# A down projection turned round: stationary weights, rows turned by VectorE, scattered in quarters

## The chip, the cores and the metric

The program runs on one core of one Trainium2 chip. The metric is the device time of one execution in microseconds (us). Before the change the median of three runs is 1775.67 us (1775.62 to 1776.62). One more execution was profiled, and every row below is from it: 1775.76 us as a run, with a span of 1773.8 us from its first to its last instruction.

## The reference, cut to what matters

Two layers of an encoder over 512 tokens of width 1024. Each has a mixer (Fourier and attention in layer 0, spatial gating in layer 1), then a mixture of experts: 64 experts of width 256, of which each token takes 8, and one shared expert.

```python
def moe_ffn(x, ...):
    ...
    hb = jax.nn.silu(xb @ w_gate[e]) * (xb @ w_up[e])     # rows of the tokens of expert e
    return (hb @ w_down[e]) * rw[:, None]                 # scaled by the routing weight
    ...
    routed = jax.ops.segment_sum(yb.reshape(P, D), row_tok, num_segments=T + 1)[:T]
    shared = (jax.nn.silu(xt @ sh_gate) * (xt @ sh_up)) @ sh_down
    return (routed + shared).reshape(B, S, D)

x = layer_norm(DEEPNORM_ALPHA * x + ffn, ...)
```

All is float32. 512 tokens with 8 experts each are 4096 rows a layer, 64 an expert on average. An expert's three matrices are 1 MB each and are used by nothing else, so 192 MB of weights pass through the core in each layer's experts.

## The kernel before, in words

Each expert has NB = 96 slots for rows. A table (`slot_table`, made for four experts at a time) says which token sits in which slot; an expert with more than 96 tokens would be finished by `overflow`, which does nothing on these inputs beyond its tests. An empty slot's index lies outside the destination and its row is dropped.

The experts run one after the other on five engines, each with its own instruction stream and semaphores between them. For expert n:

- SP loads weights (`load_experts`, L506): `ring` has four slots. Gate and up of expert n are loaded into the slot of expert n-4 when that expert's up matmuls are done (L517), the down weights of n-1 when the down matmuls of n-5 are done (L520). SP issues in order.
- POOL gathers token rows (`gather`, L1543): a copy of the slot's index list, then three indirect DMAs, each of 128 pieces of 1 KB (32 slots times the four quarters of a row). VectorE turns them in 32x32 blocks into `xgT` (`turn_tokens`, L1327), two experts ahead of their use.
- TensorE (`gate_up`, L682): weights stationary, the 96 tokens moving, 64 columns of weights into each half of the PSUM partitions, so two halves run side by side. A float32 matmul shows as two instructions in the trace. ScalarE applies silu, VectorE multiplies into `hT`.
- TensorE, one expert later (`down`, L693): `hT` stationary (96 slots), the down weights moving in 512 columns, so that a row of the output is a partition. `expert_step` (L707) issues gate/up of n and then down of n-1.
- ScalarE and VectorE (`half_out`, L984 and L1333) each scale one half of the rows by the routing weight `w_slot` into one of two buffers `ysb`.
- POOL scatters (`scatter`, L1562): it copies the index list, waits for both halves and for the landing of the scatter before, then one indirect DMA adds the 96 rows of 4 KB to `acc` in DRAM. The wait is there since two adds to one token's row in flight together would lose one.

In POOL's stream the gather of expert n+4 stands before the scatter of n. In VectorE's step the order is: the product `hT`, `turn_tokens`, the slot table of the next four experts (in every fourth step), `choose` (which slots a token of a later expert has), `half_out`. On TensorE the slot table's matmuls (`pick_table`, `place_table`) stand ahead of every fourth step.

After the last expert TensorE does the shared down projection (`shared_down`, L673), VectorE adds it to the residual (`add_shared`, L1319), ScalarE loads the sum from DRAM when all scatters have landed (L1014 to L1016), and VectorE adds it tile by tile (`sum_ready`, L1175) ahead of the layer norm. `acc` is zeroed at the start by POOL (L1600 to L1604).

## Time and profile before

| | |
|---|---|
| median of three runs | 1775.67 us |
| the profiled execution as a run / its span | 1775.76 / 1773.8 us |
| TensorE matmuls (PE) busy | 1700.6 us, 96% |
| weight loads of TensorE (PEld) | 1154.6 us, 65% |
| VectorE (DVE) / ScalarE (ACT) / GpSimd (POOL) busy | 635.9 / 243.6 / 654.7 us |
| moved by DMA | 527.38 MB, 297 GB/s over the span |
| mean granted TensorE clock | 0.986 of full speed |

PE and PEld run side by side. The 16 DMA engines are shared by all queues: q1 is SP's, q10 ScalarE's, q0 the software queue that POOL's DMAs go through. A queue's share is the time of its packets as a share of 16 engines' span. The experts of layer 0 run from about 267 to 877 us, those of layer 1 from about 1128 to 1734 us; between them lie the layer norms and the mixer of layer 1.

### The profile page before, as it was taken

What the parts mean: (1) busy time and instruction counts of PE and PEld (TensorE: products, weight loads), DVE (VectorE), ACT (ScalarE), POOL (GpSimd) and SP (SyncE); (2) the same over time, 40 slices, a digit from 0 to 9 for tenths busy, and PEclk for the clock granted to TensorE, in tenths of its full rate; (3) what the DMA queues carried; (4) which work ended last, traced back from release to release, by engine and by line L of the source; (5) the groups of instructions that cost most, each with busy time, mean ns of one, the idle gap of its engine ahead of it and who ended that gap; (6) DMA issues with size and microseconds to landing.
All of it is one profiled execution on the core that took longest, in us unless ns stands there. A gap on an engine that the chain in (4) does not pass through costs nothing.

```text
span 1773.8 us, 47940 instructions
## 1 busy us (share of the span) xinstructions
PE 1700.6 (96%) x19932; PEld 1154.6 (65%) x19933; DVE 635.9 (36%) x1294; ACT 243.6 (14%) x457; POOL 654.7 (37%) x794
## 2 busy tenths in 40 slices
PE   6999999999999999999979999999999999999994
PEld 4576467777776777777634456676777777777771
DVE  4645363332322233332264054523333233233226
ACT  0046110101110011011013012011011011011010
POOL 0200025455545555545200000545545555555440
PEclk9999999999999999999989999999999999999997
DMA  7450049999999999999572125599999999999963
GB/s 304 117 173 1 36 187 368 386 391 387 389 392 383 364 387 387 387 392 387 155 256 95 48 107 202 220 393 390 391 386 391 375 389 388 391 387 387 390 228 105
DMA packets 106725, 527.38 MB, mean 297 GB/s; under 512 B 20720, under 2 KB 23416, under 8 KB 56736
## 3 DMA queue, kind: packets, MB, share of 16 engines
q1 hardware_dynamic: 65808, 435.58, 60.4%
q0 software_dynamic: 35488, 76.62, 16.9%
q10 hardware_dynamic: 5360, 14.20, 2.2%
q8 instruction: 52, 0.85, 0.2%
q14 instruction: 17, 0.14, 0.0%
HBM read 498.25 MB, written 61.60 MB: 316 GB/s over the span
## 4 chain that ended last, share of the span: by engine, by line
PE 89%; DMA 5%; DVE 4%; issue 1%; ACTq 0%; POOL 0%; ACT 0%; DVEq 0%; POOLq 0%; SPq 0%
PE ps L560 87%; DMA sum<-work 3%; DMA xperm<-tokens,work 2%; PE ps L836 1%; PE ps L575 1%; DVE xres L1143 1%; DMA lnp<-in_ln_in_b 0%; DVE work L1247 0%; DVE work L1132 0%; DVE xres L1179 0%; DVE xres L1146 0%; DVE work L1338 0%; POOL xperm L1554 0%; PE ps L802 0%; DVE work L1330 0%
## 5 line engine op out<-in xcount | busy, mean ns | idle before, releaser
L560 PEld LDWEIGHTS ps<-work,ring 128*64 128x64 f32 x16384 | 684.0, 139 | 88.1 <-issue 84.2
L560 PE MATMUL ps<-work,ring 128*64 128x96 f32 x16384 | 708.0, 247 | 2.3 <-DVE work L1347 1.2
L560 PE MATMUL ps<-ring,work 128*96 128x512 f32 (+1 forms) x1152 | 525.1, 601 | 0.2 <-issue 0.2
L1554 POOL DMA_INDIRECT xperm<-tokens,work x384 | 395.0, 1029 | 188.6 <-POOL work L1549 106.7
L560 PEld LDWEIGHTS ps<-ring,work 128*96 128x96 f32 (+1 forms) x1152 | 180.7, 166 | 249.9 <-issue 234.5
L1575 POOL DMA_INDIRECT sum<-work x128 | 189.7, 1482 | 415.3 <-DMA sum<-work 254.4
L1347 DVE TENSOR_TENSOR work<-work,ps 128x192 f32<-128x192 f32 x128 | 45.3, 354 | 591.3 <-PE ps L560 435.7
L989 ACT ACTIVATE work<-ps,work 96x512 f32<-96x512 f32 x128 | 87.5, 684 | 767.0 <-PE ps L560 760.2
L1330 DVE STREAM_TRANSPOSE work<-xperm 128x768 f32<-128x768 f32 x128 | 124.7, 975 | 122.1 <-DMA xperm<-tokens,work 121.6
L560 PE MATMUL ps<-ring,xT 128*128 128x512 f32 (+1 forms) x384 | 154.4, 561 | 0.0
L1538 POOL DMA_DIRECT2D tokens<-xperm x8 | 4.4, 552 | 380.8 <-ACT xperm L951 380.8
L560 PE MATMUL ps<-xT,ring 128*128 128x512 f32 (+3 forms) x384 | 142.2, 528 | 0.0
L1338 DVE TENSOR_SCALAR work<-ps,work 96x512 f32<-96x512 f32 x128 | 95.0, 742 | 129.5 <-PE ps L560 129.5
L560 PEld LDWEIGHTS ps<-ring,xT 128*128 128x128 f32 x384 | 73.0, 192 | 75.7 <-issue 74.2
L560 PEld LDWEIGHTS ps<-xT,ring 128*128 128x128 f32 x384 | 71.5, 195 | 64.4 <-issue 59.6
L1549 POOL COPY work<-work 128x3 int32 (+1 forms) x128 | 87.7, 685 | 50.3 <-DVE work L1260 50.2
L560 PE MATMUL ps<-work 128*96 (+5 forms) x928 | 79.4, 255 | 13.4 <-DVE work L1247 10.2
L997 ACT ACTIVATE work<-ps 128x192 f32<-128x192 f32 x128 | 42.4, 331 | 359.0 <-PE ps L560 352.3
L560 PEld LDWEIGHTS ps<-work 128*96 128x96 bf16 (+3 forms) x928 | 62.8, 139 | 39.7 <-issue 34.5
L1247 DVE TENSOR_TENSOR work<-work,consts 128x384 bf16<-128x384 f32 x128 | 66.9, 531 | 0.1
L575 PE MATMUL ps<-consts,xres 128*128 128x128 f32 x128 | 20.4, 311 | 27.8 <-DVE xres L1146 27.8
L575 PEld LDWEIGHTS ps<-consts,xres 128*128 128x128 f32 x128 | 18.8, 197 | 33.5 <-issue 20.8
(132 smaller groups left out, 680.9 us busy)
## 6 DMA issues: line engine op xcount, KB each, us to landing
ring<-in_exp_w_gate SPq DMA_DIRECT2D x128, 1024.0 KB
ring<-in_exp_w_up SPq DMA_DIRECT2D x128, 1024.0 KB
ring<-in_exp_w_down SPq DMA_DIRECT2D x128, 1024.0 KB, 13.2
xperm<-tokens,work POOLq DMA_INDIRECT x384
ring<-in_o_w_in SPq DMA_DIRECT2D x8, 768.0 KB
sum<-work POOLq DMA_DIRECT2D x8, 512.0 KB, 9.7
tokens<-xperm POOLq DMA_DIRECT2D x8, 512.0 KB, 2.9
xperm<-sum ACTq DMA_DIRECT2D x8, 512.0 KB, 6.2
```

The lines of the kernel that those rows point to most:

```text
L560: return nc.tensor.matmul(o, lhsT, rhs, start=first, stop=last)
L575: ins = nc.tensor.transpose(ps[:, 4 + (2 * tt + hf) % 4, k * P:(k + 1) * P], xres[:, tt, j::NK], ident)
L836: ins = nc.tensor.transpose(ps[:, 4 + h, c * P:(c + 1) * P], probs[:, m % 2, h, c * P:(c + 1) * P], ident)
L989: nc.scalar.activation(ysb[0:NB, b, 512:1024], ps[0:NB, bank, :], ACT.Copy, scale=w_slot[0:NB, bass.ds(m, 1)]).then_inc(y_act, 1)
L997: nc.scalar.activation(sil[:, b, :], ps[:, 2, 0:FC * NB], ACT.Silu).then_inc(silu_done, 1)
L1247: nc.vector.tensor_tensor(pick[:, b, :, :], bc(rankm[:, :, bass.ds(e, 1)], [P, NT, NB]), bc(iota.unsqueeze(1), [P, NT, NB]), ALU.is_equal) ...
L1330: nc.vector.transpose(xgT[:, b, :, :].rearrange("p j (k s) -> p k j s", s=32), xg[:, u, :, :].rearrange("p k (j f) -> p k j f", f=32)).the ...
L1338: nc.vector.tensor_scalar(ysb[0:NB, b, 0:512], ps[0:NB, bank, :], w_slot[0:NB, bass.ds(m, 1)], None, ALU.mult)\
L1347: nc.vector.tensor_tensor(hT[:, b, :, :], sil[:, b, :].rearrange("p (c s) -> p c s", c=FC), ps[:, 3, 0:FC * NB].rearrange("p (c s) -> p c ...
L1549: pool.tensor_copy(idx4_cur[:, BLOCKS * u:BLOCKS * (u + 1)], idx4_tab[:, bass.ds(n * BLOCKS, BLOCKS)]).then_inc(idx_cp, 1)
L1554: pool.indirect_dma_start(out=xg[:, u, k, :], out_offset=None, in_=xs[l].rearrange("t (a c) -> (t a) c", a=4), in_offset=bass.IndirectOffs ...
L1575: pool.indirect_dma_start(out=acc[l], out_offset=bass.IndirectOffsetOnAxis(ap=idx_cur[0:NB, u:u + 1], axis=0), in_=ysb[0:NB, b, :], in_off ...
```

## The change

The down projection takes the form of gate/up: 64 columns of the down weights are stationary, `hT` moves, and the output has the model's columns on the partitions and the 96 slots along the row. VectorE turns it back in 32x32 blocks, in two halves, which puts quarter q of slot 32k+s on partition 32q+s, 256 columns for each k. ScalarE scales these by a weight that now must stand on every quarter's partition, so the weights are spread over the partitions by four small matmuls a quad (`spread_weights`). The rows are scattered as three indirect DMAs of 128 pieces of 1 KB, with the same index list as the gather's, so the table's index columns are no longer made (three columns of `tab` in place of six). Even experts add to one sum in DRAM, odd ones to another; a scatter no longer waits for the one before, but for the one two before it, by way of the buffer. ScalarE makes the copies of the index lists that POOL made. At the end of a layer the even sum is loaded first and added between the shared additions, the odd sum goes through a slot of `ring`.

```diff
@@ TensorE: down
                     if not first:
                         pe.wait_ge(y_dve, n + base)
-                        pe.wait_ge(y_act, n + base)
-                    for hf in range(2):
+                    for j in range(NK):
                         for c in range(FC):
-                            ins = mm(ps[0:NB, bank + hf, :], hT[:, u % 2, c, :], d[:, c, hf * 512:(hf + 1) * 512],
-                                     c == 0, c == FC - 1)
+                            for half in range(2):
+                                ins = mm(ps[64 * half:64 * half + 64, bank + j // 4, (j % 4) * NB:(j % 4 + 1) * NB],
+                                         d[:, c, 512 * half + j:512 * half + 512:NK], hT[:, u % 2, c, :], c == 0, c == FC - 1)
+                        if j == 3:
+                            ins.then_inc(down_half, 1)
                     ins.then_inc(down_mm, 1)
...
+                def spread_weights(q):
+
+                    pe.wait_ge(pi_mid, 3 * q + (l * 3 * QUADS + 3))
+                    for k in range(4):
+                        ins = mm(ps[32 * k:32 * k + 32, 7, 408:408 + 4 * BLOCKS], mine32[0:NB, :], pi_spread[0:NB, :], True, True)
+                    ins.then_inc(spread_mm, 1)
...
                     for u in range(SLOTS):
                         expert_step(q * SLOTS + u, u)
+                        if u == 1:
+                            spread_weights(q + 1)
@@ ScalarE
+                def rows_out(m, b, first):
+
+                    act.wait_ge(y_dve, m + (base + 1))
                     if not first:
-                        act.wait_ge(scattered[b], (m - b) * 8 + 16 * (l * E // 2))
-                    nc.scalar.activation(ysb[0:NB, b, 512:1024], ps[0:NB, bank, :], ACT.Copy,
-                                         scale=w_slot[0:NB, bass.ds(m, 1)]).then_inc(y_act, 1)
+                        act.wait_ge(scattered[b], (m - b) * 8 * BLOCKS + 16 * BLOCKS * (l * E // 2))
+                    nc.scalar.activation(idx_cur[:, BLOCKS * b:BLOCKS * (b + 1)], idx4_tab[:, bass.ds(m * BLOCKS, BLOCKS)], ACT.Copy)
+                    for k in range(BLOCKS):
+                        ins = nc.scalar.activation(ysb[:, b, k, :], yrows[:, b, k, :], ACT.Copy,
+                                                   scale=w_slot[:, bass.ds(m * BLOCKS + k, 1)])
+                    ins.then_inc(y_act, 1)
+
+                def gather_index(n, u):
+
+                    nc.scalar.activation(idx4_cur[:, BLOCKS * u:BLOCKS * (u + 1)], idx4_tab[:, bass.ds(n * BLOCKS, BLOCKS)], ACT.Copy)\
+                        .then_inc(idx_cp, 1)
...
+                rows_out(E - 1, 1, False)
+
+                act.wait_ge(scattered[0], 16 * BLOCKS * (l + 1) * E // 2)
+                for tt in range(NT):
+                    act.dma_start(xperm[:, tt, :], acc[l][0][tt * P:(tt + 1) * P, :]).then_inc(tile_in[tt], 16)
                 overflow_act(act, l)
 
                 act.wait_ge(acc_ready, l + 1)
                 for tt in range(NT):
-                    act.dma_start(xperm[:, tt, :], acc[l][tt * P:(tt + 1) * P, :]).then_inc(acc_in[tt], 16)
+                    act.dma_start(odd_sum(l, tt), acc[l][1][tt * P:(tt + 1) * P, :]).then_inc(acc_in[tt], 16)
@@ VectorE
+                def turn_rows(m, b, first, bank=4):
+
                     if not first:
-                        dve.wait_ge(scattered[b], (m - b) * 8 + 16 * (l * E // 2))
-                    nc.vector.tensor_scalar(ysb[0:NB, b, 0:512], ps[0:NB, bank, :], w_slot[0:NB, bass.ds(m, 1)], None, ALU.mult)\
-                        .then_inc(y_dve, 1)
+                        dve.wait_ge(y_act, m + (base - 1))
+                    for half, ready in ((0, down_half), (1, down_mm)):
+                        dve.wait_ge(ready, m + (base + 1))
+                        ins = nc.vector.transpose(yrows[:, b, :, :].rearrange("p k (f j) -> p k j f", j=NK)[:, :, 4 * half:4 * half + 4, :],
+                                                  ps[:, bank + half, 0:4 * NB].rearrange("p (j k s) -> p k j s", k=BLOCKS, s=32))
+                    ins.then_inc(y_dve, 1)
...
+                    chosen()
                     if turn:
                         turn_tokens(n + 2, (u + 2) % SLOTS, b)
                     between()
                     if not (first and u == 0):
-                        half_out(n - 1, 1 - b, first and u < 3)
+                        turn_rows(n - 1, 1 - b, first and u < 3)
...
-                for n in range(2 * NT):
+                for n in range(4):
                     add_shared(n)
+                add_even(0)
+                add_shared(4)
+                add_shared(5)
+                add_even(1)
+                add_shared(6)
+                add_even(2)
+                add_shared(7)
+                add_even(3)
@@ POOL
-                    pool.tensor_copy(idx4_cur[:, BLOCKS * u:BLOCKS * (u + 1)], idx4_tab[:, bass.ds(n * BLOCKS, BLOCKS)]).then_inc(idx_cp, 1)
                     pool.wait_ge(idx_cp, n + (base + 1))
...
-                    pool.wait_ge(y_dve, n + (base + 1))
                     pool.wait_ge(y_act, n + (base + 1))
-                    if not (first and u == 0):
-                        pool.wait_ge(scattered[1 - b], (n - u) * 8 + (16 * ((u + 1) // 2) + 16 * (l * E // 2)))
                     pool.sem_inc(pool_tick, 1)
-                    pool.indirect_dma_start(
-                        out=acc[l], out_offset=bass.IndirectOffsetOnAxis(ap=idx_cur[0:NB, u:u + 1], axis=0),
-                        in_=ysb[0:NB, b, :], in_offset=None, bounds_check=T - 1, oob_is_err=False,
-                        compute_op=ALU.add).then_inc(scattered[b], 16)
+                    for k in range(BLOCKS):
+                        pool.indirect_dma_start(
+                            out=acc[l][b].rearrange("t (a c) -> (t a) c", a=4),
+                            out_offset=bass.IndirectOffsetOnAxis(ap=idx_cur[:, BLOCKS * b + k:BLOCKS * b + k + 1], axis=0),
+                            in_=ysb[:, b, k, :], in_offset=None, bounds_check=4 * T - 1, oob_is_err=False,
+                            compute_op=ALU.add).then_inc(scattered[b], 16)
...
             for l in range(DEPTH):
-                for lo in range(0, T + NB, P):
-                    hi = min(lo + P, T + NB)
...
+                for b in range(2):
+                    for lo in range(0, T + NB * b, P):
+                        hi = min(lo + P, T + NB * b)
```

## Rows read from the trace of the kernel before

**Rows 1.** Page, the chain that ended last, by engine.

```profile
PE 89%; DMA 5%; DVE 4%; issue 1%; ACTq 0%; POOL 0%; ACT 0%; DVEq 0%; POOLq 0%; SPq 0%
```

**Rows 2.** Timeline of PE, 600 to 660: start, us, engine, line, what, xcount.

```profile
603.60 5.51 PE L560 MATMUL ps<-work,ring 128*64 128x96 f32 x128
609.04 3.67 PE L560 MATMUL ps<-ring,work 128*96 128x512 f32 x8
...
641.11 5.51 PE L560 MATMUL ps<-work,ring 128*64 128x96 f32 x128
```

**Rows 3.** Windows: us, busy per engine (PE, PEld, DVE, ACT, POOL), clock, DMA share, GB/s.

```profile
600.00:700.00 100.00, 100.00 (x1477) 71.93 (x1477) 32.48 (x68) 10.83 (x21) 53.16 (x64) 1.00 1.02 387
850.00:855.00 5.00, 5.00 (x62) 3.26 (x58) 1.33 (x2) 0.00 (x0) 1.69 (x2) 1.00 0.77 207
1500.00:1600.00 100.00, 100.00 (x1504) 72.82 (x1501) 31.82 (x67) 10.48 (x21) 53.43 (x64) 1.00 1.02 390
...
1710.00:1715.00 5.00, 5.00 (x70) 3.30 (x70) 0.00 (x0) 0.68 (x1) 1.54 (x3) 1.00 0.30 98
```

**Rows 4.** Line L503 (down weights) in 1430:1470, then in 1660:1700.

```profile
L503 SPq DMA_DIRECT2D ring<-in_exp_w_down x5: 332/333/333, 1431.8 to 1469.3; - x5
DMA to landing us min/median/max: 11.7/12.0/12.2
...
L503 SPq DMA_DIRECT2D ring<-in_exp_w_down x4: 332/333/333, 1667.4 to 1694.4; - x4
DMA to landing us min/median/max: 19.3/19.6/19.8
```

**Rows 5.** Timeline, the end of layer 0 and (last row) of layer 1.

```profile
864.80 5.51 PE L560 MATMUL ps<-work,ring 128*64 128x96 f32 x128
...
877.18 13.90 PE L560 MATMUL ps<-xT,work 128*128 128x512 f32 x32
...
892.49 1.23 DVE L1179 TENSOR_TENSOR xres<-xres,xperm 128x1024 f32<-128x1024 f32 x1 [0.69 <-DVE xres L1323]
...
1721.39 5.51 PE L560 MATMUL ps<-work,ring 128*64 128x96 f32 x128
```

**Rows 6.** Timeline of POOL, 603 to 620; idle time ahead in brackets.

```profile
607.15 1.48 POOL L1575 DMA_INDIRECT sum<-work  x1 [2.91 <-DMA sum<-work]
...
609.68 1.05 POOL L1554 DMA_INDIRECT xperm<-tokens,work  x1 [0.85 <-POOL work L1549]
611.04 1.00 POOL L1554 DMA_INDIRECT xperm<-tokens,work  x1 [0.30 <-issue]
...
616.39 1.48 POOL L1575 DMA_INDIRECT sum<-work  x1 [2.84 <-DMA sum<-work]
```

**Rows 7.** Lines by form: busy us, mean ns, idle before and what ended it.

```profile
L1575 POOL DMA_INDIRECT sum<-work x128 | 189.7, 1482 | 415.3 <-DMA sum<-work 254.4 <-issue 136.8 <-DVE work L1338 19.6
L1330 DVE STREAM_TRANSPOSE work<-xperm 128x768 f32<-128x768 f32 x128 | 124.7, 975 | 122.1 <-DMA xperm<-tokens,work 121.6
```

**Rows 8.** Timeline of PE, transposes of one tile of the residual rows.

```profile
223.51 1.04 PE L575 MATMUL ps<-consts,xres 128*128 128x128 f32 x8
```

**Rows 9.** Page, DMA queues of the run: packets, MB, share of 16 engines.

```profile
q1 hardware_dynamic: 65808, 435.58, 60.4%
q0 software_dynamic: 35488, 76.62, 16.9%
q10 hardware_dynamic: 5360, 14.20, 2.2%
```

**Rows 10.** DMA queues in 1718:1740, scatters with no weights beside them.

```profile
q0 software_dynamic: 364, 0.68, 24.5%
```

**Rows 11.** Chain in order of time, 870 to 900: the last scatter of layer 0.

```profile
880.99 5.05 DMA sum<-work
```

**Rows 12.** Timeline of the start: POOL's stores of zeros, ScalarE's first load behind them.

```profile
48.42 8.84 POOL L1603 DMA_DIRECT2D sum<-work  x10 [47.44 <-PE ps L560]
...
111.94 0.33 ACTq L1050 DMA_DIRECT2D work<-in_router_w  x1
```

More of the change, by code:

```diff
@@ L203, in build @@
         xs = [nc.dram_tensor(f"tokens{l}", [T, D], F32).ap() for l in range(DEPTH)]
-        acc = [nc.dram_tensor(f"sum{l}", [T + NB, D], F32).ap() for l in range(DEPTH)]
+        acc = [[nc.dram_tensor(f"sum{l}_{b}", [T + NB * b, D], F32).ap() for b in range(2)] for l in range(DEPTH)]
         def rings(item, lo, hi):
@@ L231, in expert, with odd_sum @@
                     w[:, 4096:6144].rearrange("p (c d) -> p c d", c=FC))
-        x_in, const_in, bconst_in = [sem(f"x_in{tt}") for tt in range(NT)], sem("const_in"), sem("bconst_in")
+        def odd_sum(l, tt):
+            return rings(IT_EXP[l] + E - 3, tt * D, (tt + 1) * D)
+        tile_in, const_in, bconst_in = [sem(f"tile_in{tt}") for tt in range(NT)], sem("const_in"), sem("bconst_in")
         slot_full = [sem(f"slot_full{s}") for s in range(SLOTS)]
@@ L542, in _ @@
             sp.wait_ge(acc_in[NT - 1], 16)
-            for n in range(1, 4):
-                load_owin(n)
+            load_owin(2)
+            load_owin(3)
+            sp.wait_ge(acc_sum, NT)
+            load_owin(1)
             sp.wait_ge(v_mm, NT)
@@ L669, in moe @@
                 pick_table(0)
[L670 removed]
+                shared_in(u, 1, 6, 0, 2 * P)
+                spread_weights(0)
+                shared_in(u, 1, 6, 2 * P, T).then_inc(shg_mm, 1)
                 base = l * E
@@ L997, in expert_step, with quad @@
                     nc.scalar.activation(sil[:, b, :], ps[:, 2, 0:FC * NB], ACT.Silu).then_inc(silu_done, 1)
+                    if more is not None:
+                        if u == 0:
+                            act.wait_ge(idx4_done, more + (l * QUADS + 1))
+                        gather_index(n + SLOTS, u)
                     if not (first and u == 0):
-                        half_out(n - 1, 1 - b, first and u < 3)
-                def quad(q, first):
+                        rows_out(n - 1, 1 - b, first and u < 3)
+                def quad(q, first, last=False):
                     act.wait_ge(idx_done, q + (l * QUADS + 1))
                     for u in range(SLOTS):
-                        expert_step(q * SLOTS + u, u, first)
+                        expert_step(q * SLOTS + u, u, first, None if last else q + 1)
                 quad(0, True)
@@ L1314, in moe @@
                 shared_mul(0)
+                weights(0)
                 for b in range(4):
@@ L1331, in turn_tokens, with expert_step @@
                                         xg[:, u, :, :].rearrange("p k (j f) -> p k j f", f=32)).then_inc(xgT_done, 1)
-                def half_out(m, b, first, bank=4):
-                    dve.wait_ge(down_mm, m + (base + 1))
+                def turn_rows(m, b, first, bank=4):
                     if not first:
-                        dve.wait_ge(scattered[b], (m - b) * 8 + 16 * (l * E // 2))
-                    nc.vector.tensor_scalar(ysb[0:NB, b, 0:512], ps[0:NB, bank, :], w_slot[0:NB, bass.ds(m, 1)], None, ALU.mult)\
-                        .then_inc(y_dve, 1)
-                def expert_step(n, u, turn, first, between):
+                        dve.wait_ge(y_act, m + (base - 1))
[4 more added lines that the diff above has]
+                    ins.then_inc(y_dve, 1)
+                def expert_step(n, u, turn, first, chosen, between):
                     b = u % 2
@@ L1352, in expert_step @@
                     if not (first and u == 0):
-                        half_out(n - 1, 1 - b, first and u < 3)
+                        turn_rows(n - 1, 1 - b, first and u < 3)
                 def quad(q, first=False, last=0):
@@ L1361, in between, with chosen @@
                                 slot_table(q + 1)
+                            if u == 2 and last < 2:
+                                weights(q + 1)
+                        def chosen():
                             if last < 1:
                                 choose(q * 4 + (8 + u), u, False, q + 2)
-                        expert_step(q * SLOTS + u, u, last < 2 or u < SLOTS - 2, first, between)
+                        expert_step(q * SLOTS + u, u, last < 2 or u < SLOTS - 2, first, chosen, between)
                 turn_tokens(0, 0, 0)
@@ L1591, in moe @@
                 for b in range(2):
-                    pool.wait_ge(scattered[b], 16 * (l + 1) * E // 2)
+                    pool.wait_ge(scattered[b], 16 * BLOCKS * (l + 1) * E // 2)
                 overflow_pool(pool, l)
@@ L1624, in constants @@
     p = np.arange(P)
-    c = np.zeros((P, 128 + 512 + 64 + NB + 2 + 33), np.float32)
+    c = np.zeros((P, 128 + 512 + 64 + NB + 2 + 33 + 3), np.float32)
     c[:, 0:128] = np.eye(P)
```

113 lines of the change are left out of this document (61 added, 52 removed).

## The prediction

> **What bounds the kernel now.** I read the chain of waits first: PE carries 89% of it [rows 1], so the first guess is that TensorE's work per expert is the time. TensorE's timeline gives that work [rows 2]: gate and up of one expert take 5.44 us (603.60 to 609.04), the eight instructions of the down projection follow without a gap, and four experts with one slot table repeat every 37.51 us (603.60 to 641.11), 9.38 us an expert. Of 37.51, four gate/ups are 21.76; a down is 3.6 (the 3.67 of its row less the overlap with what follows), four are 14.4, and 1.35 is left for the slot table.
>
> Then the windows by stage [rows 3], and there the picture changes: in the same stretch the 16 DMA engines are busy too, share 1.02 at 387 to 390 GB/s. An expert asks for 3.15 MB of weights and, with 4096 routed rows over 64 experts, 64 rows of 4 KB gathered and as many scattered, 0.52 MB. 3.67 MB at 388 GB/s is 9.46 us. So the transfers need as long as TensorE, and a little longer. The landing times of the down weights show it directly [rows 4]: around 1450 us they land 12.0 us after their issue, around 1680 us 19.6 us after it. 7.6 us more in some 25 experts is 0.3 us an expert by which the stream falls behind a TensorE that takes 9.38. TensorE doesn't feel it, since four weight slots give each transfer about three steps, 27 us. At the end of a layer the lead shows: weights stop coming near 850 (207 GB/s in 850 to 855) and near 1710 (share 0.30 after), while TensorE starts its last gate/up at 864.80 and 1721.39 [rows 3, 5].
>
> A third chain is nearly as long: POOL's scatters start at 607.15 and 616.39, 9.24 apart, each behind the landing of the one before [rows 6]; 254 us of POOL's idle time is that wait [rows 7].
>
> **The change part by part.** *Down projection.* Eight instructions with 512 moving columns become 64 (32 pairs of 64-column halves) of the same form as gate/up, which takes 5.44 for 64 pairs, 85 ns a pair. At that rate a down is 2.72. What is new is the step of 8 between stationary columns. The nearest row with this step is the transpose of the residual rows [rows 8]: eight instructions, 128 strided columns loaded for each, in 1.04 us, at most 130 ns each. So a pair costs 85 to 130 ns, a down 2.72 to 4.16; I take 2.72, as that row's 1.04 holds the last one's tail too. The weights' spreading (four small matmuls a quad) is no more than the slot table's rate: 20 matmuls in 1.35, so some 0.5 for its eight instructions. A quad becomes 21.76 + 10.88 + 1.35 + 0.5 = 34.5, 8.62 an expert: 0.76 less than now, nearly 100 us over 128 experts if TensorE alone set the time.
>
> The Trainium skill speaks against this edit: by "TensorE: Matmul & The Clock Gate", section on LDWEIGHTS, a load takes its column count over 1.2 in ns, so two loads of 64 would hold a pair at 107 ns and a down at 3.4. Gate/up's 85 ns a pair, loads included [rows 2], differs, and the measurement decides; by the rule the quad would be 37.3 and TensorE would gain nothing (a rival below).
>
> *Turning and scaling.* VectorE's two half transposes replace one copy from PSUM. 768 columns take 975 ns [rows 7], so two times 384 about 1.0 us, and not over 2. ScalarE does three scaled copies and two index copies in place of one copy: its 21 instructions take 10.8 us in 100 [rows 3], so five some 2.5. Both engines are idle for over half of the step (32 and 11 us busy in 100 [rows 3]), and the next down needs the bank only a gate/up later (5.44), so I cost this at nothing; uncovered it would be about 3 us an expert.
>
> *POOL.* The two index copies leave (ScalarE now makes the lists, a step ahead). Three scatters of 128 pieces stand for one of 96 rows. A gather of 128 pieces of 1 KB runs 1.00 us with 0.30 of idle ahead, the scatter of 96 rows 1.48 [rows 6]. So a quarter scatter costs 1.3 (like the gather, also 128 pieces of 1 KB) to 1.98 + 0.3 = 2.28 (1.48 scaled from 96 to 128 pieces). POOL's step is then 3 x 1.3 + 0.85 for the wake-up + 3 x 1.3 to 2.28, 8.7 to 11.6; I take 8.7, the row of the same shape. The wait for the scatter before goes; what is late next is the rows' own readiness and, two steps back, the buffer's landing. Queued behind a waiting scatter is the gather for five experts on, and behind that VectorE's turn of its tokens, which already waits 121.6 us in all [rows 7]; the gather's issue moves some 2.6 us later, and its tokens are used by TensorE a step or more after the turn, so I cost that at nothing.
>
> *Transfers.* The bytes stay; each row is added in four pieces. From the queue table [rows 9]: the weights' queue moves 435.58 MB in 60.4% of 1773.8, 407 GB/s; the software queue 76.62 MB in 16.9%, 300 us. Of these 33.55 MB are scattered rows; the other 43.1 at 407 GB/s are 106 us, which leaves 194, 1.52 us an expert for the adding. Pieces that share a packet cost nothing more. As packets of their own: two queues of unlike packet size, 364 GB/s at 2.6 KB (14.20 MB, 2.2%) and 407 at 6.6 KB, give about 20 ns a packet; three more for 64 rows over 16 engines is 0.24 us an expert, 31 us in all. If small adds are paced by latency, as the lone scatters after the weights are ([rows 10]: 0.68 MB in 24.5% of 22 us, 126 GB/s against 173), 0.56 an expert, 72 us. The software queue counts 35488 packets, fewer than the 32768 gathered pieces and 8192 rows together, so pieces do share packets; I take 6 us, and keep 0 and 72.
>
> The Trainium skill, "DMA: Bandwidth & Descriptors", section on why small descriptors are slow, charges about three cycles a packet beside 32 bytes a cycle: four pieces of 1 KB cost 7% over one of 4 KB. By it the term would be some 13 us in place of 6, and the time 1768; no run here shows a 1 KB add.
>
> *What this makes of a layer.* With TensorE at 8.62 the weights' 9.46 sets the step, and TensorE's last gate/up starts when its weights are there. I put this at 849 (the last down weights, 1.05 MB, land behind them at 207 GB/s) and 1710. The last down then ends 5.44 + 2 x 2.72 = 10.9 later, at 859.9 and 1720.9, against 877.2 and 1733.8 (864.80 and 1721.39 + 5.44 + two downs [rows 5]): 17.3 and 12.9 us earlier.
>
> *The end of a layer.* Before, the first sum with the routed rows comes 15.3 us after the last down (892.49 [rows 5]), behind 13.9 of shared down projection. After: turn and scale 2.2, the last even scatter still being issued until about 3.8, the third odd scatter starts at 6.4, lands 5.05 later as a lone one does [rows 11], and its load follows. Four additions of the even sum, 1.2 each, stand between VectorE's shared additions and need the even load at about 12. I get 20 us in place of 15.3, so 4.5 a layer, 9 in all, between 3 (the loads' delay alone) and 16. The eight more stores of zeros at the start cost nothing: ten are issued by 57 us, 0.9 us apart, and the first that waits for them is at 111.94 [rows 12]; eight more of 0.5 MB at 388 GB/s are 11 us.
>
> Against the profiled execution's 1775.76 (span 1773.8 and 2 us around it; the median of the runs is 1775.67): 1775.8 - 17.3 - 12.9 + 9 + 6 = 1760.6. I predict 1761 us.
>
> **The rivals.** *Dearer adds.* The stream is the bound, so each us an expert goes straight to the end: 31 to 72 in place of 6 gives 1786 to 1827. For it: lone scatters run at 126 GB/s. Against: shared packets.
>
> *POOL becomes the bound (the other side).* At 1.78 a quarter scatter (1.48 + 0.3) its step is 3.9 + 0.85 + 5.34 = 10.1, 0.7 over today's 9.38 in some 61 steps a layer: +85, 1775.8 + 85 + 9 - 2 (the last downs) = about 1868. It decides from a quarter of 1.6 us up. For it: the scatter's 1.48 for fewer pieces than the gather's 1.00; against: it handled three times the gather's bytes.
>
> *The strided loads set TensorE's pace.* From 109 ns a pair nothing is won: 1785 (only the end's 9 us are paid); at 130, 10.1 an expert, about 1868. For it the transpose row, against it gate/up's step of 2 at 85.
>
> *Transfers aren't the limit.* If the engines can take more than the 388 GB/s, TensorE paces: 125 x 0.76 = 95 less, 1775.8 - 95 + 9 = 1690. Against it the share of 1.02 and the growing landing times.
>
> **How the numbers follow.** My forecast 0.52 (1740 to 1775 by its own bounds), dearer adds 0.18, POOL 0.15, strided loads 0.09, transfers no limit 0.06. A measurement of this kernel tells 0.2%, 3.6 us, from no change. Faster: 0.47 of the forecast's 0.52, all of the last 0.06, 0.01 of the adds, 0.54. Same: 0.10, from the forecast's upper end and the lower ends of adds and loads. Slower: 0.36. The range 1735 to 1845 leaves out the transfers' rival and most of POOL's.
>
> **What would show it.** Right: TensorE's downs of 2.7 us with gaps of about 0.8 us ahead of gate/up that end with the weights' arrival; DMA share still 1.0 at about 388 GB/s; landing times of the down weights near 20 us from early in each layer; quarter scatters near 1.0 us. Wrong: TensorE without gaps and a DMA share well under 1 (transfers no limit, or strided loads if downs stay at 3.5); POOL without idle time; the software queue's share of the run well above its 16.9%.

## The result, and the profile after

The changed kernel takes 1894.92 us (median of three runs, 1879.39 to 1901.68) against 1775.67: 1.065 times the time before, 95% interval 1.055 to 1.076. The profiled execution took 1894.92 us, span 1893.1, 119 us more than that of before. The forecast was 1761. In runs 2 and 4 below, the profiled execution was over 1.5% above the fastest of its kernel: the medians count it, the ratios leave it out.

The page of the changed kernel: busy time by engine, DMA queues (packets, MB, share of 16 engines), and the chain that ended last.

```profile
PE 1769.4 (93%) x27388; PEld 1524.4 (81%) x27389; DVE 754.1 (40%) x1430; ACT 340.3 (18%) x963; POOL 1030.4 (54%) x802
...
q1 hardware_dynamic: 65808, 435.58, 58.2%
q0 software_dynamic: 77600, 80.93, 20.1%
...
PE 71%; issue 8%; DMA 7%; POOL 6%; DVE 6%; ACT 1%; ACTq 0%; POOLq 0%; DVEq 0%; SPq 0%
```

Against [rows 1, 9]: PE falls from 89% of the chain to 71%; POOL rises from nothing to 6%, "issue" (time in which an engine waited for nothing that the profile shows) from 1 to 8%, DMA and VectorE by 2% each. The software queue has twice the packets. Its TensorE timeline around one quad (four experts):

```profile
605.50 1.82 PE L573 MATMUL ps<-work 128*96 x16
607.17 0.81 PE L573 MATMUL ps<-work,tok_all 128*128 128x384 bf16 x4
607.91 18.56 PE L573 MATMUL ps<-work,ring 128*64 128x96 f32 x384
626.40 0.25 PE L573 MATMUL ps<-work,consts 96*32 96x12 f32 x8
...
642.16 4.14 PE L573 MATMUL ps<-work,ring 128*64 128x96 f32 x64 [0.18 <-DVE xT L1391]
...
647.88 0.81 PE L573 MATMUL ps<-work,tok_all 128*128 128x384 bf16 x4
```

The 384 instructions from 607.91 are two gate/ups of 5.44 us and two downs, so a down takes (18.56 - 10.88) / 2 = 3.84 us, more than the 3.6 before [rows 2], and not 2.72. The slot table's first sixteen matmuls take 1.82. The quad (607.17 to 647.88) is 40.71 us against 37.51, and in it TensorE waits for VectorE's turn of the rows (L1391). By windows (columns as in [rows 3]):

```profile
600.00:700.00 100.00, 98.36 (x1940) 95.19 (x1937) 38.20 (x71) 17.73 (x60) 76.83 (x60) 1.00 1.02 361
1500.00:1600.00 100.00, 97.61 (x1970) 95.13 (x1970) 36.18 (x65) 16.13 (x56) 78.83 (x61) 1.00 1.03 366
```

The DMA share is as full as before, at 361 to 366 GB/s in place of 387 to 390. POOL is busy 77 to 79 us of 100 and, with the 0.30 us between two of its DMAs, nearly all of the time. What holds POOL, VectorE and ScalarE together is in the timeline of all engines, 600 to 632:

```profile
601.78 1.00 POOL L1623 DMA_INDIRECT xperm<-tokens,work  x1 [0.30 <-issue]
...
609.94 0.98 DVE L1382 STREAM_TRANSPOSE work<-xperm 128x768 f32<-128x768 f32 x1 [6.03 <-DMA xperm<-tokens,work]
...
610.85 1.58 DVE L1391 STREAM_TRANSPOSE xT<-ps 128x384 f32<-128x384 f32 x2
...
612.78 1.31 ACT L1021 ACTIVATE work<-xT,work 128x256 f32<-128x256 f32 x3
...
614.96 1.77 POOL L1636 DMA_INDIRECT sum<-work  x1 [1.81 <-ACT work L1021]
...
618.89 1.54 POOL L1636 DMA_INDIRECT sum<-work  x1 [0.31 <-issue]
...
623.47 1.00 POOL L1623 DMA_INDIRECT xperm<-tokens,work  x1 [0.30 <-issue]
...
629.96 0.98 DVE L1382 STREAM_TRANSPOSE work<-xperm 128x768 f32<-128x768 f32 x1 [6.45 <-DMA xperm<-tokens,work]
```

Read it as a circle: the last DMA of a gather is issued by 602.78, and VectorE waits 6.03 us until those tokens have landed. It turns them (609.94) and only then the finished rows (610.85), ScalarE scales these (612.78), POOL, which has waited 1.81 us for them, issues their scatters (614.96 to 620.43), and behind the scatters comes the next gather of the circle (to 624.47), whose tokens VectorE turns at 629.96. From turn to turn it is 20.0 us, from gather to gather 21.7, for a circle that covers two experts; a second circle, for the experts between, runs beside it. The groups by line show the same:

```profile
L1636 POOL DMA_INDIRECT sum<-work x384 | 610.4, 1590 | 227.8 <-issue 123.4 <-ACT work L1021 102.9 <-DVE work L1382 1.5
...
L1382 DVE STREAM_TRANSPOSE work<-xperm 128x768 f32<-128x768 f32 x128 | 124.9, 977 | 502.1 <-DMA xperm<-tokens,work 502.1
```

A quarter scatter takes 1.59 us. POOL waits 102.9 us for scaled rows (L1021), VectorE 502 us for gathers, four times the 121.6 of [rows 7]. The ends of the layers:

```profile
934.43 14.00 PE L573 MATMUL ps<-xT,work 128*128 128x512 f32 x32
...
956.89 1.23 DVE L1226 TENSOR_TENSOR xres<-xres,ring 128x1024 f32<-128x1024 f32 x1 [3.19 <-DMA ring<-sum]
...
1846.01 14.00 PE L573 MATMUL ps<-xT,work 128*128 128x512 f32 x32
...
1868.07 1.23 DVE L1226 TENSOR_TENSOR xres<-xres,ring 128x1024 f32<-128x1024 f32 x1 [3.59 <-DMA ring<-sum]
```

From the start of the shared down projection, behind the last down, to the first routed sum it is 22.5 and 22.1 us, against 15.3 [rows 5].

So after the result there were three theories. L: TensorE's own work got longer (strided loads, slot table). Q: POOL's issue, and the circle through VectorE's in-order stream. M: the transfers, with 1 KB adds in packets of their own.

### The profile page after: what moved, and what is told of

Its sections match the earlier page's. It is cut to its first block, busy times and chain, and to the rows that moved or that the text cites. A ratio compares the mean times of both kernels' runs of the same rounds, so it can differ in the third digit from the quotient of the medians.

```text
span 1893.1 us, 63578 instructions
## 1 busy us (share of the span) xinstructions
PE 1769.4 (93%) x27388; PEld 1524.4 (81%) x27389; DVE 754.1 (40%) x1430; ACT 340.3 (18%) x963; POOL 1030.4 (54%) x802
## 3 DMA queue, kind: packets, MB, share of 16 engines
q0 software_dynamic: 77600, 80.93, 20.1%
## 4 chain that ended last, share of the span: by engine, by line
PE 71%; issue 8%; DMA 7%; POOL 6%; DVE 6%; ACT 1%; ACTq 0%; POOLq 0%; DVEq 0%; SPq 0%
PE ps L573 69%; DMA xperm<-tokens,work 6%; POOL sum L1636 4%; POOL xperm L1623 3%; DVE xT L1391 2%; PE ps L864 1%; DMA sum<-work 1%; PE ps L588 1%; ACT work L1021 1%; DVE xres L1189 1%; DMA lnp<-in_ln_in_b 0%; DVE work L1178 0%; DVE xres L1226 0%; DVE xres L1192 0%; DVE work L1382 0%
## 5 line engine op out<-in xcount | busy, mean ns | idle before, releaser
L573 PE MATMUL ps<-work,ring 128*64 128x96 f32 x24576 | 1204.0, 260 | 40.4 <-DVE xT L1391 35.7
L573 PEld LDWEIGHTS ps<-work,ring 128*64 128x64 f32 x24576 | 1186.8, 165 | 58.3 <-issue 55.3
L1636 POOL DMA_INDIRECT sum<-work x384 | 610.4, 1590 | 227.8 <-issue 123.4
L1623 POOL DMA_INDIRECT xperm<-tokens,work x384 | 398.2, 1037 | 173.8 <-issue 146.8
L1391 DVE STREAM_TRANSPOSE xT<-ps 128x384 f32<-128x384 f32 x256 | 205.3, 874 | 21.6 <-PE ps L573 21.1
L1019 ACT ACTIVATE work<-work 128x3 int32 (+1 forms) x128 | 26.3, 206 | 922.9 <-DVE xT L1391 917.0
L1021 ACT ACTIVATE work<-xT,work 128x256 f32<-128x256 f32 x384 | 167.1, 498 | 0.0
L573 PE MATMUL ps<-work 128*96 (+5 forms) x928 | 100.2, 260 | 11.8 <-issue 6.9
L573 PEld LDWEIGHTS ps<-work 128*96 128x96 bf16 (+3 forms) x928 | 75.6, 138 | 28.6 <-issue 14.0
L573 PE MATMUL ps<-ring,work 128*128 128x512 f32 x128 | 55.4, 592 | 0.0
L1666 POOL DMA_DIRECT2D sum<-work x18 | 15.8, 1510 | 68.1 <-PE ps L573 47.9
L1027 ACT ACTIVATE work<-work 128x3 int32 (+1 forms) x120 | 23.5, 196 | 155.5 <-DVE work L1307 155.5
```

What stands on the lines that cost most here:

```text
L573: return nc.tensor.matmul(o, lhsT, rhs, start=first, stop=last)
L1019: nc.scalar.activation(idx_cur[:, BLOCKS * b:BLOCKS * (b + 1)], idx4_tab[:, bass.ds(m * BLOCKS, BLOCKS)], ACT.Copy)
L1021: ins = nc.scalar.activation(ysb[:, b, k, :], yrows[:, b, k, :], ACT.Copy, scale=w_slot[:, bass.ds(m * BLOCKS + k, 1)])
L1027: nc.scalar.activation(idx4_cur[:, BLOCKS * u:BLOCKS * (u + 1)], idx4_tab[:, bass.ds(n * BLOCKS, BLOCKS)], ACT.Copy)\
L1391: ins = nc.vector.transpose(yrows[:, b, :, :].rearrange("p k (f j) -> p k j f", j=NK)[:, :, 4 * half:4 * half + 4, :], ps[:, bank + half, ...
L1623: pool.indirect_dma_start(out=xg[:, u, k, :], out_offset=None, in_=xs[l].rearrange("t (a c) -> (t a) c", a=4), in_offset=bass.IndirectOffs ...
```

## The experiments

Each ratio below is to the kernel before on the same chip, which ran at 1775.7, 1780.2, 1778.5 and 1777.2 us in the four groups of runs.

**1. Side by side columns alone (e1_contig)**

```diff
-  d[:, c, 512 * half + j:512 * half + 512:NK], hT[...]
+  d[:, c, 512 * half + 64 * j:512 * half + 64 * j + 64], hT[...]
```

> The stationary columns of the down weights are taken side by side (64 in a row) instead of every eighth; the sum in DRAM then holds its columns in another order, which VectorE undoes when it adds the two sums at the end of a layer (two additions of 512 columns in place of one of 1024). Nothing else changes. Theory L (TensorE's strided loads): a down falls from 3.9 to 2.7 us (122 to 85 ns a pair); if TensorE alone set the step of 10.2 us an expert, the 124 steps give back about 144 us, 1751. Theory Q (POOL and its loop through VectorE): three adding scatters and three gathers occupy POOL for 3 x 1.9 + 3 x 1.36 = 9.8 us an expert whatever TensorE does; the downs get shorter, TensorE gets gaps instead, and the time stays between 1860 and 1895. Theory M (transfers: the 1 KB adds travel as packets of their own): as Q, 1850 to 1895, with TensorE waiting for weights rather than for turned tokens. I expect Q's 1865, with TensorE's waits ended by VectorE.

Measured: 1931.71 us, 1.087 (1.084 to 1.091): a miss, 67 us over what I expected and slower than the change itself. What TensorE waits for in layer 0 (us in all, times, longest):

```profile
PE ps L579 <- DVE xT L1400: 76.4, 32, 5.2
```

and a window and a down of the same run, columns as above:

```profile
1500.00:1600.00 100.00, 87.55 (x1836) 84.52 (x1838) 36.62 (x68) 17.63 (x59) 72.73 (x56) 0.91 0.95 335
...
1502.49 5.39 PE L579 MATMUL ps<-work,ring 128*64 128x96 f32 x64 [5.35 <-DVE xT L1400]
```

L1400 is the turn of the rows: TensorE has time and waits for VectorE, so L alone falls, and M too (no wait for weights). What was not foreseen is the clock: 0.91 of full speed here against 1.00 in the same window of the changed kernel. The down at 1502.49, behind a wait of 5.35 us, takes 5.39 us at a granted clock of 0.50 (the lower level, 1.2 GHz); at 1.00 such a down takes 2.6 (run 4). That this makes the whole 37 us over the change is argued, not shown.

**2. One scatter of three (e2_onepiece)**

```diff
-  for k in range(BLOCKS):
+  for k in range(1):
```

> Only the first of an expert's three scatters is issued, so two thirds of the routed rows are missing in the sum; the downs stay strided. POOL's step falls to about 6.0 us and two thirds of the added bytes go. Theory L: TensorE needs 39.6 us for four experts by its own instructions (the shortest quads of the changed kernel), so only the waits above that go: about 34 us in layer 0 and 20 in layer 1, a little at the ends, 1830 to 1850. Theories Q and M alone (TensorE has slack): back to the kernel before or under it, 1750 to 1780.

Measured: 1839.85 us, 1.033 (1.029 to 1.037). With POOL at a third of its scatters, TensorE still needs 39.6 to 39.7 us in most quads of layer 1: L's floor is real, and the scatters cost what lies above it.

**3. Rows ahead of tokens in VectorE's step (e3_rowsfirst)**

```diff
-  if turn:
-      turn_tokens(n + 2, ...)
   between()
   ... turn_rows(n - 1, ...)
+  if turn:
+      turn_tokens(n + 2, ...)
```

> In VectorE's step the turn of the rows of the expert before stands ahead of the turn of the gathered tokens, so rows no longer wait behind a late gather; all of the work stays. If the loop gather - turn of tokens - turn of rows - scaling - scatter - gather (21 us for two experts in the changed kernel) makes the waits, they shrink to POOL's own 9.8 and TensorE's 9.9: 1840 to 1865. If POOL's issue or the transfers themselves are full, nothing changes: 1880 to 1900. I expect 1855.

Measured: 1846.78 us, 1.040 (1.037 to 1.043), 48 us under the change with all of its work in it. The turn of the tokens now waits 173.8 us in place of 502, and POOL's wait for scaled rows falls from 102.9 us to 55.0, as much as the run wins:

```profile
L1636 POOL DMA_INDIRECT sum<-work x384 | 608.7, 1585 | 184.3 <-issue 126.8 <-ACT work L1021 55.0 <-DVE work L1382 2.1
...
L1382 DVE STREAM_TRANSPOSE work<-xperm 128x768 f32<-128x768 f32 x128 | 122.6, 959 | 173.9 <-DMA xperm<-tokens,work 173.8
```

TensorE's timeline is now gapless in most quads, which gives its own quad:

```profile
661.44 1.85 PE L573 MATMUL ps<-work 128*96 x16
663.14 0.81 PE L573 MATMUL ps<-work,tok_all 128*128 128x384 bf16 x4
663.88 18.58 PE L573 MATMUL ps<-work,ring 128*64 128x96 f32 x384
...
702.80 0.81 PE L573 MATMUL ps<-work,tok_all 128*128 128x384 bf16 x4
```

663.14 to 702.80 is 39.66 us, 2.15 over the 37.51 before. The downs give 4 x (3.85 - 3.6) = 1.0 of it, the slot table 1.0 (661.44 to 663.88 is 2.44; before it was some 1.4), the spreading of the weights 0.2. Some later quads take 41.3; in the one from 742.4, which has no wait in it, the first 4.6 us run at a granted clock of 0.63.

**4. Both of 1 and 2 (e4_contig_onepiece)**

```diff
+  d[:, c, 512 * half + 64 * j:512 * half + 64 * j + 64]   # as in 1
+  for k in range(1):                                      # as in 2
```

> Side by side stationary columns, and only the first of the three scatters (two thirds of the routed rows missing in the sum). TensorE's own quad is then 39.6 - 4 x 1.16 = 35.0 us, POOL's step 6.0. If the weights' transfers are the next bound, as the prediction had it (9.46 us an expert less the dropped adds, some 9.0), the experts take 9.0 to 9.4 and the run 1720 to 1770, with DMA share at 1.0 and down weights landing near 20 us after their issue. If transfers are not the bound, TensorE paces at 8.75 and the run is near 1695. If it stays above 1800, neither loads nor scatters were the cause.

Measured: 1750.72 us, 0.983 (0.978 to 0.988). In its timeline, 1476.22 to 1492.22, two gate/ups and two downs:

```profile
1476.22 16.06 PE L579 MATMUL ps<-work,ring 128*64 128x96 f32 x384
```

A down of side by side columns is (16.06 - 10.88) / 2 = 2.6 us, 81 ns a pair against 120 strided. Most of its quads in layer 1 are 35.0 or 36.7 us, and no wait of TensorE ends with weights; so the time lies in the range that I had given for full transfers, but not for that reason. Together with 1 and 2: the loads and the scatters are two bounds that lie side by side, and taking one away shows the other.

**5. The edits of 1 and 3, all scatters (e5_contig_rowsfirst)**

```diff
+  d[:, c, 512 * half + 64 * j:512 * half + 64 * j + 64]   # as in 1
+  turn_rows(n - 1, ...); turn_tokens(n + 2, ...)          # as in 3
```

> Both edits together: side by side stationary columns in the down projection and VectorE's turn of the rows ahead of the turn of the tokens. All of the work is done. TensorE's own quad is then 35.0 us (seen in the run with one scatter). Theory Q (POOL's issue is the next bound): POOL goes back to back at 3 x 1.88 + 3 x 1.36 = 9.7 us an expert, 38.9 a quad, so hardly anything is won over the 39.65 of the strided run: 1820 to 1840. Theory M (1 KB adds overload the transfers): the quads come out longer than POOL's own, with POOL waiting for landings: above 1840. If neither is full, transfers at some 390 GB/s allow 37.6 a quad: 1780 to 1790. I expect 1828.

Measured: 1842.78 us, 1.037 (1.032 to 1.043), 15 us over what I expected and no better than 3 within the noise, although TensorE's own quad is 35 (run 4). POOL's timeline, one expert:

```profile
609.90 1.07 POOL L1635 DMA_INDIRECT xperm<-tokens,work  x1 [0.30 <-issue]
...
613.93 1.62 POOL L1648 DMA_INDIRECT sum<-work  x1 [0.30 <-issue]
...
619.58 1.07 POOL L1635 DMA_INDIRECT xperm<-tokens,work  x1 [0.30 <-issue]
```

9.68 us, back to back. Times four that is 38.7 a quad: POOL is the bound. The quads come out near 39.7 on average, as POOL still waits 49.8 us for rows, and VectorE 624 us for gathers.

**6. Writes in place of adds (e6_noadd), and adds that are dropped (e9_dropped)**, both on the kernel of run 5

```diff
-  bounds_check=4 * T - 1, oob_is_err=False, compute_op=ALU.add)
+  bounds_check=4 * T - 1, oob_is_err=False)                      # e6
+  bounds_check=0, oob_is_err=False, compute_op=ALU.add)          # e9
```

> As the run before it, but the three scatters write in place of adding, so the sums are not sums; counts, pieces and bytes written are the same. It tells what the adding costs POOL and the DMA engines. If the 1.59 us of a quarter scatter is the price of adding, a plain one costs POOL the gather's 1.03, its step falls to 8.2 us and the quads to 35 to 37.5: 1730 to 1785. If direction or dropped pieces make the 1.59, nothing changes from the run before it. The software queue's share tells what reading and writing back costs: it should fall from 20% to about 15%.

> As the run with both edits (side by side columns, rows turned first), but the bound of the scatters' index list is set so low that nearly every piece is dropped: POOL issues the same three adding scatters, and the DMA engines add almost nothing; the sums lack the routed rows. Theory Q (POOL's issue of an adding scatter, 1.58 us and 0.30 between, is the bound): the time stays at 1843, or 10 to 20 us under it where gathers land sooner, with a quarter scatter still at 1.5 us or more. Theory M (the adds' packets are the bound): it falls to the time of the plain writes or under it, 1730 to 1755. If the 1.58 itself depends on what becomes of the pieces, the scatter's time falls to 1.0 and the run with it.

Measured: writes 1754.89 us, 0.990 (0.984 to 0.996); dropped adds 1801.79 us, 1.013 (1.010 to 1.016). The scatters' group of the writes:

```profile
L1648 POOL DMA_INDIRECT sum<-work x384 | 393.2, 1024 | 284.5 <-ACT work L1027 177.0 <-issue 107.2 <-ACT work L1033 0.3
```

their software queue (packets, MB, share) over the run:

```profile
q0 software_dynamic: 40736, 80.86, 13.1%
```

and a window:

```profile
1500.00:1600.00 100.00, 99.60 (x2228) 96.50 (x2226) 43.46 (x78) 20.39 (x66) 68.75 (x68) 0.98 1.02 413
```

The scatters' group of the dropped adds:

```profile
L1648 POOL DMA_INDIRECT sum<-work x384 | 606.1, 1578 | 133.2 <-issue 114.5 <-ACT work L1027 17.8 <-DVE work L1391 0.6
```

and their software queue:

```profile
q0 software_dynamic: 77600, 47.65, 9.6%
```

It is the adding that makes a quarter scatter 1.58 us: a plain write of the same pieces takes 1.02, like a gather, and an add that moves almost nothing is no cheaper for POOL. Of the 88 us between adds and writes, some 41 go with the data (1843 to 1802) and 47 with POOL's time and what else a write saves (1802 to 1755); the four executions with writes lie between 1733 and 1774, so the split is rough. The 41 miss both theories, at most 20 for Q and some 90 or more for M: without the data POOL's wait for rows falls from 49.8 us to 17.8, which points to gathers that land sooner when no adds run beside them; that is argued. The packets: 40736 with writes and 77600 with adds, dropped or not. The difference, 36864, is 96 for each of the 384 scatters, which fits 128 pieces in 32 packets when written and in 128 when added: written pieces share packets, added ones don't. And with writes the stream runs at 413 GB/s at the same share of 1.02 that it had at 388: the share did not say that the transfers were at their limit. With writes TensorE's quads are 35.0 and 36.65 us by turns; the longer ones begin with 5 us at a granted clock of 0.67, behind the slot table's short matmuls.

**7. The two sums alone, on the kernel before (e7_before_twosums), and the same with the old wait (e11_twosums_serial)**

```diff
-  if not (first and u == 0):
-      pool.wait_ge(scattered[1 - b], ...)         # left in e11
-  pool.indirect_dma_start(out=acc[l], ...)
+  pool.indirect_dma_start(out=acc[l][b], ...)
```

> The kernel before with one part of the change alone: even and odd experts add to two sums, a scatter waits for the one two before it and no longer for the one before, and the end of a layer has the two loads and four more additions. Down projection and scatters of whole rows stay. If the serial scatters held back nothing, the experts take the same time and only the end costs: 1775.7 plus 2 x 5 to 7 us, 1785 to 1790. If they made the long quads early in the layers (39 to 40 us in place of 37.5, some 20 us in all), 1765 to 1775. I expect 1786.

> The kernel before with two sums and the new end of a layer, but each scatter still waits for the landing of the one before. It tells whether the gain of the two sums (1760 against 1776 to 1780) is the wait or something else. If it is the wait: the long quads are back and the end costs a little more, 1777 to 1785. If it is the end's order or the split of the addresses: 1760.

Measured: 1759.61 us, 0.989 (0.986 to 0.992), where I had expected 1786; with the old wait 1783.99 us, 1.003 (1.002 to 1.004). So dropping the wait gives 24 us, and the other end of a layer costs some 5. Where the 24 lay is to be seen in the kernel before at its second quad, in the timeline of TensorE and VectorE:

```profile
337.76 0.66 PE L560 MATMUL ps<-work 128*96 x12
...
338.81 0.98 DVE L1330 STREAM_TRANSPOSE work<-xperm 128x768 f32<-128x768 f32 x1 [4.02 <-DMA xperm<-tokens,work]
...
340.38 0.67 PE L560 MATMUL ps<-work 128*96 x4 [1.95 <-DVE work L1247]
...
341.64 7.16 PE L560 MATMUL ps<-work,ring 128*64 128x96 f32 x128
```

and in a window of that last instruction group:

```profile
341.60:348.80 7.20, 7.20 (x130) 7.04 (x129) 0.00 (x0) 0.33 (x1) 3.52 (x5) 0.76 1.03 399
```

VectorE waits 4.02 us for a gather that POOL had issued behind a waiting scatter, and is late with `choose` (L1247), which stands behind that turn; TensorE waits 1.95 us for it, and the gate/up after that takes 7.16 us in place of 5.50 at a granted clock of 0.76, a mean of the two levels of 1.2 and 2.4 GHz. With two sums and no wait (e7) the same place reads

```profile
338.10 0.84 PE L567 MATMUL ps<-work 128*96 x16
338.80 0.81 PE L567 MATMUL ps<-work,tok_all 128*128 128x384 bf16 x4
339.54 5.50 PE L567 MATMUL ps<-work,ring 128*64 128x96 f32 x128
```

and from there on nearly every quad is 37.51 us; no wait of TensorE ends with `choose`, where 10.2 us did before. The run with the old wait has the wait back (1.88 us at 341.48, 9.7 us in all). The gate/up behind the 1.88 took 5.50 there, at a clock of 1.00; behind the next such wait (2.61 us at 382.09) the clock fell to 0.53. So the slow stretch doesn't follow every wait.

**8. A slot table with constant addresses, on kernel 3 (e8_fixedtable)**

```diff
-  tab[:, tt, bass.ds(q * 4 + b, 1), 3:6]
+  tab[:, tt, b, 3:6]
```

> On the run with the rows turned first (strided downs): the sixteen small matmuls of the slot table read the weights of four fixed experts in place of the quad's own, so the routed rows are scaled wrongly; their operands' addresses are constants and TensorE's sequencer has no register arithmetic between them. In the trace of the changed kernel the table takes 2.4 us, with a register operation ahead of most of its later matmuls, against 1.35 before, where the same number of operations lay under the eight long downs. If that is the reason, a quad falls from 39.65 to 38.6 or so and the run from 1847 to about 1815. If the 2.4 us come from the three narrow columns or from fetching the loop's code, it stays near 1847.

Measured: 1829.03 us, 1.030 (1.026 to 1.034). The sixteen matmuls take 0.88 us, about what they took with the old down (0.84 in the rows of run 7 above):

```profile
616.69 0.88 PE L573 MATMUL ps<-work 128*96 128x3 bf16 x16
```

The table's extra 1.0 us is address arithmetic. The same arithmetic was there before and cost nothing behind eight long matmuls; behind the 64 short ones it shows. (In run 10, where a long down stands ahead of the table again, twelve of the sixteen take 0.66 us, as at 337.76 above.) The median wins 18 us of the 32 expected, the profiled execution 30 (1820.63 against 1850.29), with most quads of layer 0 at 38.6 to 38.7; POOL's 38.7 a quad leaves nothing beyond that, but what held the other executions back is not shown.

**9. A step of four (e10_stride4), on kernel 3**

```diff
-  d[:, c, 512 * half + j:512 * half + 512:NK]
+  d[:, c, 512 * half + 256 * (j // 4) + j % 4:512 * half + 256 * (j // 4) + 256:4]
```

> The strided run with the rows turned first, with every fourth column of the down weights taken as stationary in place of every eighth (the columns of the sum then stand in another order, which is not undone). One look at a down's own length: 64 instructions in 3.9 us with a step of 8, 2.7 with a step of 1; gate and up have a step of 2 and 85 ns a pair. If the price grows with the step, about 3.1 to 3.3 (100 ns a pair); if it begins only past a certain step, 2.7; if any step above 2 costs the same, 3.9.

Measured in one execution (1853.69 us): two gate/ups and two downs take

```profile
1503.25 18.45 PE L573 MATMUL ps<-work,ring 128*64 128x96 f32 x384
```

so a down is 3.78 us, 118 ns a pair. By step: 1 gives 81, 2 (gate and up) 85, 4 gives 118, 8 gives 120. It is an edge between 2 and 4, not a slope.

**10. Half of the change (e12_half)**

```diff
+  if u % 2 == 0:      # even experts: the old down, half_out and one scatter of whole rows
+      for hf in range(2):
+          for c in range(FC):
+              ins = mm(ps[0:NB, bank + hf, :], hT[:, u % 2, c, :], d[:, c, hf * 512:(hf + 1) * 512], ...)
+      return
```

> Half of the change: odd experts have the turned down projection with side by side columns and three scatters of 1 KB pieces, even experts the old one (eight long matmuls, one scatter of whole rows), each kind with its own sum; rows stand ahead of tokens in VectorE's step, and the slot table's matmuls follow a long down. All of the work is done. If what the runs so far show adds up, TensorE's quad is 4 x 5.44 + 2 x 3.6 + 2 x 2.72 + 1.35 + 0.2 = 36.0 us, since the register operations of the slot table lie under a long down again, and POOL's is 2 x 9.7 + 2 x 5.9 = 31.2, so it is no bound: 37.51 - 36.0 in some 31 quads is 47 us under the two-sums run of 1760, and with two or three longer ends of a layer about 1720. If the transfers are full at 390 GB/s with adds among them, the quads stay at 37 to 37.5 and the run near 1750 to 1760; if the 1 KB adds slow the stream, above that.

Measured: 1761.20 us, 0.991 (0.990 to 0.993), not 1720: the same as the two sums alone. TensorE waits for weights 17 times and 15.5 us in the run, where it never does in the changed kernel and does once (0.8 us) in run 7. One of these waits:

```profile
1654.00 8.14 PE L584 MATMUL ps<-work,ring 128*64 128x96 f32 x192 [1.42 <-DMA ring<-in_exp_w_up]
```

In a window the stream then runs at 387 GB/s, with a share of 1.04:

```profile
1500.00:1600.00 100.00, 98.41 (x1796) 82.38 (x1798) 36.89 (x72) 15.84 (x52) 67.44 (x54) 0.98 1.04 387
```

So a limit of the transfers, as the prediction had it, shows where adds run beside the weights; the changed kernel is too slow to reach it. That it is the adds that hold the stream at 387, where run 6 with writes had 413, is argued. TensorE's wait for `choose` is back as well (19 times, 16.5 us in the run), so the quads of some 37 us have two causes. Of the runs that do all of the work, the two sums alone (7) and the half (10) are the fastest, 1760 and 1761 us, some 0.9% under the kernel before.

## Why the prediction was wrong

The 119 us, put together from the runs: -16 for the two sums with their new end (1776 to 1760); +87 for the turned down and the quarter scatters with VectorE's order mended (1760 to 1847), of which TensorE's quad is 2.15 x 31 = 67, the longer ends 12 (22.5 and 22.1 against 16.2 and 16.0 in run 7), and the first quads of each layer and the later ones of 41.3 the rest; +48 for the circle (1847 to 1895).

*The down's 2.72 us* was the first step that failed. The row with the step of 8 said at most 130 ns a pair, and I set it aside as holding a tail; it was the nearer row, and 120 was true. That rival had 0.09. The Trainium skill's rule of columns over 1.2 ("TensorE: Matmul & The Clock Gate", LDWEIGHTS) would have given 107 ns: the runs have 81 side by side and 120 strided, so it fits neither. Another page bears on it: "SBUF — State Buffer", in its section on the DMA port swizzle, says of 16-byte lines that a second hit in each is needed for full speed. Steps of 1 and 2 have that in float32 and steps of 4 and 8 don't, and the 81, 85, 118 and 120 ns agree with it. The same passage counts a stride of four float32 as free; the 118 ns at a step of 4 differ from that, and the measurement decides.

*The slot table's 1.35* was carried over as if it were its own work. Its price before was low because of what stood ahead of it, and the change took that away: 1.0 us a quad, in no case of the prediction. The weights' spreading was taken at 0.5 and is 0.2.

*The step set by the weights' 9.46.* Wrong for this kernel: TensorE needs 9.9, and no wait of TensorE in its trace ends with weights. The reading of the share of 1.02 as a full stream was too strong (413 GB/s with writes), the limit beside adds not far off (run 10).

*POOL's 1.3 a quarter.* I took the gather's row for an add since the shape was the same; the operation was the nearer kinship. 1.58 + 0.30 = 1.88 lies between the bounds of 1.3 and 2.28, and the rival with 1.78 and a step of 10.1 was close (9.7). Its own forecast of about 1868 came from POOL alone; in the event POOL's 9.7 and TensorE's 9.9 were both over 9.38, and rivals that I had weighed one against the other came true together.

*The gather's later issue at nothing.* 48 us. I had named the queue behind the waiting scatter (the gather, then VectorE's turn) and stopped one step early: behind that turn, in VectorE's order, stand the rows that the next scatter waits for.

*The adds at 6 us.* Pieces shared packets for the gathers and do for writes, not for adds. The queue's time rises from 17.6% of 1757.8 (run 7, whole rows) to 20.2% of 1835.4 (run 5): 61 us, within the 0 to 72 kept. On the path their data were worth up to 41 us (the pair in 6), on a kernel where POOL is the bound.

*The wait between scatters at nothing.* It was worth 24 us. The rows showed 254 us of it on POOL; that VectorE stood behind it by way of the gather, and TensorE behind VectorE, was to be seen at 338.81 and 340.38.

*The end of a layer* came out at +7.2 and +7.0 where 4.5 was taken and 1.5 to 8 kept. Turning (0.88 a half against 0.5) and scaling were taken at nothing; 35.7 us of TensorE's waits in the changed kernel end with the turn, and none once the order is mended (run 3).

## What to carry to other kernels

When two engines and the stream all run within 5% of each other, price each part of a change as if it were alone, and then ask what is left when two rivals hold at once. An operation's row is that of the same operation and the same step in memory, before that of the same shape. And for an in-order engine, follow a later operand through everything that is queued behind it until you are back at the start: a circle has a period, and that is the time.

## What the runs showed of the hardware

- A float32 matmul with 64 stationary and 96 moving columns (a pair of instructions) takes 81 and 85 ns where the stationary columns stand 1 and 2 apart, and 40% more at 4 and 8 (118 and 120).
- An indirect DMA that adds takes POOL 1.58 us for 128 pieces of 1 KB, whether they move or nearly all are dropped; one that writes takes 1.02, one that gathers 1.02 to 1.05.
- Written pieces of 1 KB went in 40736 packets of the software queue, the same pieces added in 77600: the added ones do not share packets.
- Register arithmetic ahead of sixteen small matmuls cost nothing behind long matmuls and 1.0 us behind short ones.
- A share of 1.02 of the DMA engines went with 361, 388 and 413 GB/s: it does not tell what they can carry.
- A wait of 1.95 us was followed by 1.66 us more in TensorE's next gate/up, at a granted clock of 0.76, and one of 5.35 us by a down that took twice its time, at 0.50; behind one of 1.88 us the gate/up kept its 5.50, at 1.00.
